# First half's feed-forward residual moved from VectorE to GpSimd, between its weight pieces

## The diff under test

In the second half VectorE no longer forms the residual of row tiles 0 to 4, the first gate row, or their next rows: it only takes the reciprocal of each root mean square, for GpSimd. GpSimd does the rest ahead of the `w_down` piece of a later tile: row t's residual in iteration t + 4 (two scalings and an addition in place), and in layer 0 its next row in iteration t + 6. ScalarE stores row t in iteration t + 3, after its work on the gated products. Row tiles 5 to 9 stay with VectorE, which waits once for GpSimd's last next row before it counts its own.

```diff
@@ -450,6 +450,8 @@
         s_gr = sem("gate_row_ready")
         s_xl = sem("x_old_loaded")
         s_res = sem("residual_added")
+        s_rs = sem("rstd_for_gpsimd")
+        s_gx = sem("rows_gated")
         s_xst = [sem(f"x_stored{i}") for i in range(2)]
         s_y = sem("y_stored")
         s_g = sem("gate_ready")
@@ -466,6 +468,13 @@
         def pair_no(l, half, m): return (l * 2 + half) * PAIRS + m
         def tile_no(l, half, j): return (l * 2 + half) * FT + j
         DPP = 2 * HT_
+
+        HALF_RSTD = {}
+        for l in range(L):
+            for j in range(1, FT):
+                for t, which in ((j - 3, 1), (j - 1, 0)):
+                    if 0 <= t < HT_ and (which == 0 or l < L - 1):
+                        HALF_RSTD[l, t, which] = len(HALF_RSTD) + 1
 
         def after_product(eng, key):
 
@@ -558,7 +567,39 @@
 
                 after_product(pool, ("z", l, b, NT - 1) if b < 4 else ("qkv", l, NT - 1, 2 * (b - 4) + 1) if b < 6 else ("outp", l, NT - 1, b - 6))
 
+            def half_gate(l):
+                n = (l * 2 + 1) * 2
+                pool.wait_ge(s_gl, 32 * (n + 1))
+                pool.tensor_tensor(gate_row[:, :], gate_row[:, :], x_old_row, ALU.mult).then_inc(s_gr, 1)
+                pool.wait_ge(s_gr, n + 1)
+
+            def half_residual(l, t):
+                r = res_no(l, 1, t)
+                x, c = x_tile(t), ST_TILE + 2 * (r % 2)
+                pool.wait_ge(s_rs, HALF_RSTD[l, t, 0])
+                pool.tensor_scalar(x, x, stat[:, c:c + 1], None, ALU.mult).then_inc(s_gx, 1)
+                pool.wait_ge(s_gx, 2 * (l * HT_ + t) + 1)
+                pool.tensor_tensor(x, x, halves(gate_row[:, :]), ALU.mult).then_inc(s_gx, 1)
+                pool.wait_ge(s_gx, 2 * (l * HT_ + t) + 2)
+                pool.wait_ge(s_xl, 16 * (r + 1))
+                pool.tensor_tensor(x, x, x_old[:, :, :], ALU.add).then_inc(s_res, 1)
+
+            def half_norm(l, t):
+                r = res_no(l, 1, t)
+                x, c = x_tile(t), ST_TILE + 1 + 2 * (r % 2)
+                pool.wait_ge(s_rs, HALF_RSTD[l, t, 1])
+                pool.wait_ge(s_xst[r % 2], 16 * (r // 2 + 1))
+                pool.tensor_scalar(x, x, stat[:, c:c + 1], None, ALU.mult).then_inc(s_xn, 1)
+
             for i, (src, m, n, (hi, lo), (kind, l, b)) in enumerate(pieces):
+                if kind == "down" and b > FT:
+                    j = b - FT
+                    if j == 1:
+                        half_gate(l)
+                    if l < L - 1 and 0 <= j - 6 < HT_:
+                        half_norm(l, j - 6)
+                    if 0 <= j - 4 < HT_:
+                        half_residual(l, j - 4)
                 pool.wait_ge(s_raw[i % RAW_SLOTS], 16 * (i // RAW_SLOTS + 1))
 
                 if kind == "block":
@@ -1284,13 +1325,14 @@
                     for j in range(FT):
                         if half == 1 and j == 0:
                             load_gate(l, 1, 0)
-                        store_waiting()
                         for c in range(2):
                             silu_chunk(j, c)
                         for c in range(2):
                             gated_chunk(j, c)
                         if half == 1 and j == 0:
                             load_after_gate(l, 1, 0)
+                        if half == 1 and 0 <= j - 3 < HT_:
+                            residual_store(*waiting.pop(0))
                         if half == 1 and 1 <= j <= HT_:
                             residual(l, 1, j - 1)
                         for key in ahead(l, half, j):
@@ -1402,6 +1444,9 @@
                 r = res_no(l, which, t)
                 c = tile_rstd(ST_TILE + 1 + 2 * (r % 2))
                 dve.wait_ge(s_xst[r % 2], 16 * (r // 2 + 1))
+                if which and t == HT_:
+
+                    dve.wait_ge(s_xn, xn_count(l + 1, 0) + HT_)
                 dve.tensor_scalar(x_tile(t), x_tile(t), c, None, ALU.mult).then_inc(s_xn, 1)
 
             for t in range(2, 4):
@@ -1671,6 +1716,13 @@
                         hi, lo = (x[:, c * 320:(c + 1) * 320] for x in act_ring(half, j % 4))
                         dve.tensor_tensor(lo, ps[:, 2 + c, 0:320], hi.bitcast(F32), ALU.subtract).then_inc(s_al, 1)
 
+                    def half_rstd(t, which):
+
+                        std_seen[0] += 1
+                        dve.wait_ge(s_std, std_seen[0])
+                        o = ST_TILE + which + 2 * (res_no(l, 1, t) % 2)
+                        dve.reciprocal(stat[:, o:o + 1], stat[:, o:o + 1]).then_inc(s_rs, 1)
+
                     def add_down(m):
                         for n in range(DPP):
                             t, c = divmod(n, 2)
@@ -1688,19 +1740,15 @@
 
                     for m in range(PAIRS):
                         for j in (2 * m, 2 * m + 1):
-                            norm_waiting()
+                            for t, which in ((j - 4, 1), (j - 2, 0)):
+                                if half and (l, t, which) in HALF_RSTD:
+                                    half_rstd(t, which)
                             for c in range(2):
                                 gated_product(j, c)
                             for c in range(2):
                                 gated_low(j, c)
                             if j % 2 == 0 and m:
                                 add_down(m - 1)
-                            if half == 1 and j == 0:
-                                form_gate(l, 1, 0)
-                            if half == 1 and 1 <= j <= HT_:
-                                residual(l, 1, j - 1)
-                                if l < L - 1:
-                                    waiting.append((l, 1, j - 1))
                             for key in ahead(l, half, j):
                                 split_row_bank(key)
                     add_down(PAIRS - 1)
```

## The computation

```python
h = _rmsnorm(x, g_pre_ffn[l]) * (1 + sc2) + sh2
f = (jax.nn.silu(h @ w_gate[l]) * (h @ w_up[l])) @ w_down[l]
x = x + ga2 * _rmsnorm(f, g_post_ffn[l])
```

## The kernel as it stood

| | |
|---|---|
| median of the timed runs | 3656.64 us |
| profiled execution, its span | 3658.1 us, 3656.3 us |
| PE busy | 3349.8 us (92%) |
| DVE busy | 1516.3 us (41%) |
| ACT busy | 1022.2 us (28%) |
| POOL busy | 1394.8 us (38%) |
| granted TensorE clock, 1440 to 1460 us | 1.00 |
| granted TensorE clock, 1460 to 1480 us | 0.83 |
| granted TensorE clock, 1480 to 1500 us | 1.00 |
| granted TensorE clock, 1500 to 1520 us | 0.91 |

### Profiler output for the unedited kernel

The page is one execution under the profiler, slowest core; times in us unless marked ns, Lnnn a source line. Parts: engine busy times, 40 slices in busy tenths (PEclk is TensorE's granted clock), DMA queues, the critical chain, the costliest instruction groups (busy, mean ns, idle before and its releaser), DMA issues. The chain is left out here.

```text
span 3656.3 us, 48441 instructions
## 1 busy us (share of the span) xinstructions
PE 3349.8 (92%) x19532; PEld 3021.6 (83%) x19532; DVE 1516.3 (41%) x2567; ACT 1022.2 (28%) x2218; POOL 1394.8 (38%) x804
## 2 busy tenths in 40 slices
PE   4997888979999999999988978998899999999996
PEld 2986777867899998889988767886789999899996
DVE  3115666654323423433333156876433333352223
ACT  2323455554200101300014234776320010120001
POOL 2210588910545454445431202000054445455441
PEclk7998999989999999999999989998999999999998
DMA  6204554522322223322223145112232222242221
GB/s 208 68 24 145 164 158 142 165 87 75 121 70 77 80 79 89 106 79 76 75 69 104 44 124 138 30 26 65 76 124 76 75 70 79 78 131 86 78 75 64
DMA packets 400317, 338.21 MB, mean 92 GB/s; under 512 B 109784, under 2 KB 327592, under 8 KB 400096
## 3 DMA queue, kind: packets, MB, share of 16 engines
q1 hardware_dynamic: 249808, 233.18, 20.8%
q10 hardware_dynamic: 150288, 101.93, 9.6%
HBM read 283.19 MB, written 51.87 MB: 92 GB/s over the span
## 5 line engine op out<-in xcount | busy, mean ns | idle before, releaser
L592 POOL TENSOR_SCALAR w_hi<-raw 128x1024 fp32r<-128x1024 f32 (+2 forms) x400 | 435.3, 1088 | 2153.1 <-PE ps L609 2042.9
L594 POOL TENSOR_TENSOR w_lo<-raw,w_hi 128x1024 fp32r<-128x1024 f32 (+2 forms) x400 | 967.5, 2419 | 33.4
L607 PE MATMUL ps<-ht_lo,w_hi 128*128 128x320 f32 x2816 | 874.2, 310 | 4.9 <-DVE ht_lo L1362 3.0
L608 PE MATMUL ps<-ht_hi,w_lo 128*128 128x320 f32 x2816 | 872.4, 310 | 0.0
L609 PE MATMUL ps<-ht_hi,w_hi 128*128 128x320 f32 x2816 | 872.3, 310 | 0.0
L607 PE MATMUL ps<-w_lo,ht_hi 128*128 128x512 f32 (+2 forms) x2040 | 788.3, 386 | 57.7 <-DVE ht_lo L1362 22.2
L608 PE MATMUL ps<-w_hi,ht_lo 128*128 128x512 f32 (+2 forms) x2040 | 781.8, 383 | 0.0
L609 PE MATMUL ps<-w_hi,ht_hi 128*128 128x512 f32 (+2 forms) x2040 | 780.1, 382 | 0.0
L607 PEld LDWEIGHTS ps<-ht_lo,w_hi 128*128 128x128 f32 x2816 | 530.8, 189 | 8.1 <-DVE ht_lo L1362 3.8
L608 PEld LDWEIGHTS ps<-ht_hi,w_lo 128*128 128x128 f32 x2816 | 531.0, 189 | 1.6
L609 PEld LDWEIGHTS ps<-ht_hi,w_hi 128*128 128x128 f32 x2816 | 530.7, 188 | 0.0
(11 more groups left out here) (130 smaller groups left out, 3571.1 us busy)
## 6 DMA issues: line engine op xcount, KB each, us to landing
raw<-in_w_gate_dram SPq DMA_DIRECT2D x88, 512.0 KB, 3.8
raw<-in_w_up_dram SPq DMA_DIRECT2D x88, 512.0 KB, 3.8
raw<-in_w_down_dram SPq DMA_DIRECT2D x88, 512.0 KB, 3.5
raw<-in_w_mod_dram SPq DMA_DIRECT2D x80, 512.0 KB, 4.2
x_rows<-tokm ACTq DMA_DIRECT2D x30, 512.0 KB, 5.1
x_old<-x_rows ACTq DMA_DIRECT2D x30, 512.0 KB, 4.2
kv_rows<-stage ACTq DMA_DIRECT2D x20, 512.0 KB, 3.3
tokm<-in_w_mod_dram SPq DMA_DIRECT2D x4, 2048.0 KB
```

Of the source, the lines that this page charges most:

```text
L592: pool.tensor_scalar(hi, r, 1.0, 0.0, ALU.mult, ALU.add).then_inc(s_whi, 1)
L594: pool.tensor_tensor(lo, r, hi.bitcast(F32), ALU.subtract).then_inc(s_w, 1)
L607: pe.matmul(out, lhs[0], rhs[1], start=first, stop=False)
L608: pe.matmul(out, lhs[1], rhs[0], start=False, stop=False)
```

## A guess before measuring

The prediction took TensorE as the bound: layer 0's half is 20.5 us longer than layer 1's, less 3.5 us gives 17 us back, all on TensorE's path, for 3640 us, from 3634 to 3650.

## Timing with the edit

Change in run time: -0.4%.

The changed kernel takes 3641.44 us (median of ten runs, 3637.35 to 3653.06) where the kernel before, run beside it, takes 3659.37 us (ten runs, 3654.36 to 3661.84): a ratio of 0.996, 95% interval 0.995 to 0.997. The difference of the medians is 17.9 us. Forecast were 3640 us and a gain of about 17 us.

The account below looks back on a forecast made before the run.

Parts of the forecast that it names:

- the loss on VectorE: Layer 0's second half: VectorE waits 20.8 us in five rows for stores, so TensorE waits 12.0 us in all.
- the store starts only after VectorE's sum: Layer 0's second half: a row's store follows VectorE's sum and a hop to ScalarE, making VectorE late to the gated product.
- 20.5 us: Gated products span 455.9 us in layer 0's second half against 435.4 us in layer 1's; stops, lower clock and transposes included.
- The term for the transposes: Layer 0's second half: transposes layer 1 lacks, about 2 to 4 us; 3.5 us subtracted from the gain.
- Layer 1 gave nothing: Layer 1's second half: it forms no next rows and has no such wait, so nothing to give.
- a second term: GpSimd's added work: about two scalings and two tensor operations a row, 6.9 us beside 10.4 us of pieces a tile.
- 3.4 us to spare: GpSimd in the second half: 17.3 us of work in the 20.7 us that a tile takes.
- weight pieces made nearly two tiles ahead: GpSimd in the second half: pieces come nearly two tiles early, so no new wait of TensorE was expected.
- the bad case: Contention stretches GpSimd's row work, ScalarE waits; ten rows lose 2 to 3 us each: 3668 us; over 0.2% slower: chance 0.03.

## Afterwards

### Why the prediction was right

**What was lost before.** The prediction put the loss on VectorE: in iterations 1 to 6 of layer 0's second half it waited for a row's store to land ahead of a tile's gated products, and TensorE stopped three times at the down products for 12.0 us. That is the main cause, and it was shown: with nothing changed but the place of the next rows' scaling and its wait, behind the gated products and down additions on the same VectorE, the kernel took 3642.32 us beside 3656.41 us before, TensorE's waits there were gone, and the half took 437.4 us from first to last gated product, against 455.9 us before and 437.2 us with the change. The arithmetic that moved to GpSimd can stay on VectorE; alone it did not cost the time.

**Why the wait cost so much.** The prediction named the wait and that the store starts only after VectorE's sum, but did not add the chain up. Root mean square, gating, adding, storing and scaling of one row took 16.7 us from one tile's low parts to the next tile's gated product, and TensorE had that product ready after 12.4 us. In a shorter chain a shorter wait is harmless: with the residual on GpSimd and the wait for the store put back on VectorE ahead of the gated product, the waits came to 4.9 us in three rows instead of 20.8 us in five, and the kernel took 3638.72 us. Some 3.9 us of the 16.7 us are row operations that were slower than elsewhere (7.3 instead of 3.4 us); what the kernel would take without that alone was not measured.

**The size.** Forecast was 20.5 us (the difference between layer 0's and layer 1's half) less 3.5 us of transposes, 17 us. The half gained 18.7 us; the medians differ by 17.9 us. The term for the transposes was put at 3.5 us and was too large: layer 0's half is now 437.2 - 435.4 = 1.8 us longer than layer 1's. That 3640 us lies as near as 1.4 us to the median of 3641.44 us is in part luck, as the kernel's runs spread over 16 us. Of the 18.7 us, 12.1 us are the stops (3.93 + 4.22 + 3.93). The lower clock behind them is worth 2.4 us after the first (12 matmuls at 0.43 instead of 0.23 us) and about 0.34 x 5 = 1.7 us after each of the others, 5.8 us in all. 0.8 us is not accounted for. Layer 1 gave nothing, as forecast: 435.4 us both times.

**What GpSimd pays.** Here a second term was mis-sized. A row was put at 6.9 us, with its two scalings at the 1.06 us of those in the weight pieces. They took 2.85 us each, so a row costs 2 x 2.85 + 2 x 2.41 = 10.5 us, and a tile with its three pieces of 1.06 + 2.41 us 20.9 us: as much as the 20.7 us that TensorE takes for a tile, where the prediction saw 3.4 us to spare. It did not matter over the few tiles that have rows: TensorE waited for no piece there, and ScalarE waited only 4.7 us for residuals, in two waits. With the scalings at 1.06 us, by leaving the reciprocals out, the kernel took 3638.41 us, no further from 3641.44 us than the runs scatter.

**What the margin hangs on.** The prediction rested it on weight pieces made nearly two tiles ahead, and named a wait of ScalarE with the next SiLU behind it only as the bad case, at 3668 us. The bad case is the limit that was met first: with eight more scalings a row on GpSimd, about 9 us, the kernel took 3676.41 us. ScalarE then waited 68.0 us for residuals in layer 0, and TensorE 19.3 us for down additions, with no wait for a piece; in layer 1 it waited 1.0 us for one piece. How much more work fits before that was not measured.

### What to carry to other kernels

When an engine with a fixed order of instructions does side work for a busy TensorE, add up that work's whole chain, with other engines' steps and the store's landing, and compare it with the time until the engine is next needed; if it is longer, take up the last step after the engine's urgent work, or a round later. Try that one-line reordering before moving the arithmetic to another engine: here it brought the same. Count a stop of TensorE at more than its length: here the three stops of some 4 us cost about half as much again in the slower clock behind them (5.8 us beside 12.1 us).

### What the runs showed of the hardware

A GpSimd scaling of 128x1024 float32 takes 2.85 us in the form with a column of scalars and one operation, and 1.06 us in the form with two immediates and two operations. A tensor operation of two inputs takes 2.41 us there and 1.22 us on VectorE (the row's addition at its quickest, in the kernel before).

VectorE's addition of a row took 3.32 us in all five rows of layer 0's second half in the kernel before, where GpSimd was at its weight pieces. It took 1.22 or 1.23 us in the changed kernel's rows 5 to 9 (1895 to 1959 us), where GpSimd has little to do: it is busy 33 of the 160 us from 1900 us on. GpSimd's operations stretched as well (L592 and L594 are the two parts of a weight piece):

```profile
1447.38 1.06 POOL L592 TENSOR_SCALAR w_hi<-raw 128x1024 fp32r<-128x1024 f32 x1
1448.52 3.26 POOL L594 TENSOR_TENSOR w_lo<-raw,w_hi 128x1024 fp32r<-128x1024 f32 x1
1451.75 2.02 POOL L592 TENSOR_SCALAR w_hi<-raw 128x1024 fp32r<-128x1024 f32 x1
```

VectorE's gating of the row (1.92 us) ran from 1447.58 to 1449.50 us and its addition (3.32 us) from 1449.54 to 1452.86 us. The addition ends 1.1 us after GpSimd's subtraction does (1451.78 us), and GpSimd's copy 0.9 us after the addition does: each takes about its undisturbed time once the other is done. The Trainium skill's page "SBUF — State Buffer" (section "SBUF: two separate sides") says that VectorE operations with two SBUF inputs and GpSimd operations that read SBUF share a pair of ports that one of them holds for a whole instruction while the other waits; the traces agree, with 3.32 us where the same addition takes 1.22 us undisturbed.
